# Modulation blocks moved between the turns ahead of the neighbourhood attention's keys, and one turn moved into the first key block

### What does this kernel compute?

```python
mod = silu(c) @ ada_w[1] + ada_b[1]            # the same for the context, from c_ctx
sh1, sc1, g1, sh2, sc2, g2 = split(mod, 6)     # parts 0 to 5; part 5 (g2) gates the MLP
x = layer_norm(ALPHA * x + g2 * mlp(h), ...)   # end of the first layer; the context likewise
h, hc = x * (1 + sc1) + sh1, ctx * (1 + sc1c) + sh1c     # second layer
q = h @ w_in[:, 0:D];  k = [h; hc] @ w_in[:, D:2*D];  v = [h; hc] @ w_in[:, 2*D:]
y = softmax(q k^T * scale + bias) v @ w_o
```

### What does the change do?

Three of the four blocks of modulation part 5, which stood one behind each of the four key blocks, now stand between the turns: behind the first, the second and the fourth row tile. The fourth stays behind the first key block. Only seven feature tiles are turned there; the eighth is turned within the first key block, ahead of its feature tile 3. The first key block is asked for ahead of all this, so that it stays ahead of the modulation blocks in the ring. ScalarE copies the modulation row out behind the second key tile and no longer behind the eighth.

```diff
-def features_by_tokens(name, col0, ntiles, n_tok, owner, mkblock, base=0, after=None, ready=None):
+def features_by_tokens(name, col0, ntiles, n_tok, owner, mkblock, base=0, after=None, ready=None, late=None):
...
                         if arriving and j == 0:
+                            if late and kt == 3:
+                                late()
                             pe.wait_ge(out_of(ready(kt)), emptied(ready(kt)))
...
-            def turn_normed(name, tiles):
+            def turn_normed(name, tiles, turned=KT, between=None):
                 per = 4 // tiles
                 for tt in range(tiles):
                     pe.wait_ge(x_ready.sem, x_ready.next())
-                    for u in range(KT // per):
+                    for u in range(turned // per):
                         o = open_unit(pe, (name, u), "dve") if tt == 0 else bank_of((name, u))
...
+                    if between:
+                        between(tt)
                 return lambda kt: (name, kt // per)
...
             wb = lambda *k: wblock(a["nat_w_in"][0], *k)
-            ready = turn_normed("h1", 4)
-            features_by_tokens("nk", D, KT, 2 * T, "act", wb, after=lambda b: modulation(1, 5, b), ready=ready)
+            ask_block(wb(0, KT, D, 2 * P))
+            fill = {0: 0, 1: 1, 3: 2}
+            ready = turn_normed("h1", 4, KT - 1, lambda tt: tt in fill and modulation(1, 5, fill[tt]))
+            last_turn = lambda: transposes(("h1", KT - 1), "dve", [X[:, tt, (KT - 1) * P:KT * P] for tt in range(4)])
+            features_by_tokens("nk", D, KT, 2 * T, "act", wb, after=lambda b: b == 0 and modulation(1, 5, 3), ready=ready, late=last_turn)
             features_by_tokens("nq", 0, KT, T, "act", wb)
...
             for t in range(KT):
                 act.wait_ge(psum_full.sem, filled(("nk", t)))
                 act_(nk[:, t, :], bank_of(("nk", t))).then_inc(act_out.sem, act_out.up())
-            mod_row(1, 5, 3)
+                if t == 1:
+                    mod_row(1, 5, 3)
```

### What does the profiler show before the change?

The page is one execution under the profiler, slowest core; times in us unless marked ns, Lnnn a source line. Parts: engine busy times, 40 slices in busy tenths (PEclk is TensorE's granted clock), DMA queues, the critical chain, the costliest instruction groups (busy, mean ns, idle before and its releaser), DMA issues.

```text
span 2698.6 us, 32512 instructions
## 1 busy us (share of the span) xinstructions
PE 2645.8 (98%) x13532; PEld 2144.1 (79%) x13532; DVE 1881.5 (70%) x2095; ACT 609.6 (23%) x1286; POOL 113.7 (4%) x90
## 2 busy tenths in 40 slices
PE   6999999999999999999999999999999999999999
PEld 3878778777777875899788888788888888878887
DVE  4566657755346558888876778787687677878766
ACT  2211111310211137212110332420021023342001
POOL 0000000000000012200000001010000000100000
PEclk8999999999999999999999999999999999999999
DMA  7432424344444543555555545355465554444653
GB/s 265 140 110 94 156 94 127 119 139 142 156 156 140 183 97 70 172 190 194 172 179 172 172 141 179 118 181 176 166 207 183 176 174 162 141 140 145 204 177 121
DMA packets 251618, 420.39 MB, mean 156 GB/s; under 512 B 35136, under 2 KB 92928, under 8 KB 251472
## 3 DMA queue, kind: packets, MB, share of 16 engines
q1 hardware_dynamic: 247968, 410.09, 46.3%
q0 software_dynamic: 2272, 5.07, 0.6%
q10 hardware_dynamic: 1232, 3.15, 0.3%
HBM read 417.22 MB, written 1.05 MB: 155 GB/s over the span
## 4 chain that ended last, share of the span: by engine, by line
PE 91%; DVE 4%; ACT 2%; issue 1%; DMA 1%; POOL 0%; ACTq 0%; DVEq 0%
PE psum L480 88%; PE psum L494 3%; DVE wgt_lo L1590 1%; DMA raw<-ada_w 1%; DVE wgt_hi L1588 1%; DVE psum L1920 0%; ACT n_prob_b L1090 0%; PE psum L753 0%; ACT xh L1090 0%; ACT L1090 0%; ACT W L1090 0%; DVE n_probT L1931 0%; DVE xl L1611 0%; DMA cst<-consts 0%; ACT psum L1090 0%
## 5 line engine op out<-in xcount | busy, mean ns | idle before, releaser
L1590 DVE TENSOR_TENSOR wgt_lo<-raw,wgt_hi 128x2048 fp32r<-128x2048 f32 (+2 forms) x344 | 771.7, 2243 | 11.8
L480 PE MATMUL psum<-wgt_hi,xh 128*128 128x512 f32 (+2 forms) x1840 | 707.7, 385 | 2.0 <-DVE xl L1599 1.4
L480 PE MATMUL psum<-wgt_hi,xl 128*128 128x512 f32 (+2 forms) x1840 | 699.9, 380 | 0.0
L480 PE MATMUL psum<-wgt_lo,xh 128*128 128x512 f32 (+2 forms) x1840 | 699.4, 380 | 0.0
L1588 DVE CAST wgt_hi<-raw 128x2048 fp32r<-128x2048 f32 (+2 forms) x344 | 411.7, 1197 | 278.1 <-PE psum L480 122.1
L480 PEld LDWEIGHTS psum<-wgt_hi,xh 128*128 128x128 f32 x1840 | 348.4, 189 | 76.6 <-issue 12.9
L480 PEld LDWEIGHTS psum<-wgt_hi,xl 128*128 128x128 f32 x1840 | 348.3, 189 | 66.9
L480 PEld LDWEIGHTS psum<-wgt_lo,xh 128*128 128x128 f32 x1840 | 348.6, 189 | 63.7
L480 PE MATMUL psum<-wgt_hi,yh 128*128 128x512 f32 x928 | 365.9, 394 | 1.5 <-DVE wgt_lo L1590 1.0
L480 PE MATMUL psum<-wgt_hi,yl 128*128 128x512 f32 x928 | 361.6, 390 | 0.0
L480 PE MATMUL psum<-wgt_lo,yh 128*128 128x512 f32 x928 | 361.4, 389 | 0.0
(11 more groups left out here) (217 smaller groups left out, 2074.9 us busy)
## 6 DMA issues: line engine op xcount, KB each, us to landing
raw<-mlp_w SPq DMA_DIRECT2D x64, 1024.0 KB, 5.3
raw<-w_in SPq DMA_DIRECT2D x60, 1024.0 KB, 5.0
raw<-ada_w SPq DMA_DIRECT2D x48, 1024.0 KB, 7.3
raw<-ffn_w_gate SPq DMA_DIRECT2D x40, 1024.0 KB, 5.1
raw<-ffn_w_up SPq DMA_DIRECT2D x40, 1024.0 KB, 5.1
raw<-ffn_w_down SPq DMA_DIRECT2D x40, 1024.0 KB, 5.0
raw<-ret_w_in SPq DMA_DIRECT2D x24, 1024.0 KB, 5.3
raw<-nat_w_in SPq DMA_DIRECT2D x12, 1024.0 KB, 6.2
```

The costliest lines, as they stand in the source:

```text
L480: return pe.matmul(o, l, r, start=start_, stop=stop, skip_group_check=True)
L1590: v.tensor_tensor(wgt_lo[:, s % RING, :size], r, wgt_hi[:, s % RING, :size], ALU.subtract).then_inc(split_done.sem, split_done.up())
```

### How fast was the old version?

| | |
|---|---|
| time, median of 3 runs (lowest to highest) | 2701.78 us (2701.16 to 2702.18) |
| the profiled execution: its time; its span | 2700.22 us; 2698.6 us |
| PE / PEld / DVE / ACT busy | 98% / 79% / 70% / 23% |
| chain that ended last, by engine | PE 91%, DVE 4%, ACT 2%, issue 1%, DMA 1% |
| granted clock of TensorE, mean | 0.993 |
| HBM | 155 GB/s over the span |

### What happened to the run time?

About level: a run takes 0.21% more time than it did.

| | before | changed |
|---|---|---|
| median (lowest to highest), 15 runs each | 2702.02 us (2699.89 to 2704.09) | 2708.18 us (2705.78 to 2710.21) |
| ratio, 95% interval | | 1.0021 (1.0014 to 1.0028) |
| the profiled execution's span | 2698.6 us | 2708.5 us |
| granted clock, mean | 0.993 | 0.989 |

The change made the kernel 6.2 us slower. The profiled execution of the changed kernel took 2710.21 us, the longest of its 15, and was already 2.9 us behind at the first turn (862.78 us against 859.92 in the earlier trace rows), in work that the change does not touch: the kernels of the experiments, with the same work ahead of it, make that turn between 858.93 and 860.62 us. Times within the stretch are therefore counted from the first turn in what follows.

A forecast was written before the change was run, and what follows sets the result against it. TensorE was taken as the limit except where it waits between the MLP and the keys. Later keys +4.7, late turns +0.5 and moved blocks -3.2 summed to +2.0 us: 2703.8 us predicted, range 2699.0 to 2706.5.

The forecast's parts named there:

- the split ahead of the first low part: VectorE, before the keys: second key block split first, 1.22 + 2.29 us; first key product near 873.4 us, not 868.7.
- what moving the blocks saves: Key products on TensorE: three modulation blocks of 1.06 us each leave the stream, so 3.2 us go.
- The late turn: Key products on TensorE: the eighth tile's four turns now stand within them and cost some 0.5 us.
- the slot of the second key block: Weight ring: modulation block 0 frees it at about 863.7 us; the load lands some 5.3 us later, near 869.1 us.
- the forecast start of the keys: First key product on TensorE: near 873.4 us instead of 868.7, +4.7 us, containing 0.9 us of delayed turns.
- the clock's loss unchanged: Stretch between MLP and keys: clock 0.83 over ten microseconds, about 1.7 us lost, the same after the change.
- the forecast sum: Whole change: +4.7 us later keys, +0.5 us late turns, -3.2 us moved blocks, giving +2.0 us.
- The other end of the forecast: Strongest alternative: split not ahead of the first low part, clock held; 0.9 + 0.5 - 3.2 - 1.7 = -3.5 us, 2698.3 us; no chance given.

The follow-up runs named there:

- the kernels of the experiments: Changed kernel with VectorE's split behind the low parts (2698.12 us) or fourth modulation block one key block later (2703.87 us); kernel before with only the early request (2705.84 us).
- the run where the clock stayed up: The changed kernel with VectorE's split of the second key block moved behind the eight low parts: 2698.12 us, ratio 0.9984 to the kernel before.

### Why the forecast had the cause and direction, but missed the size

**The main cause.** The change asks for the first key block ahead of the turns. VectorE splits weight blocks ahead of need, and ahead of each low part of the keys' operand its program splits up to one block more than had been asked for by then. With the first key block asked for early, that one block more was the second key block, and it had to be split before the first low part. That block's load could be issued only when a modulation block, used between the turns, had given up its slot in the ring. VectorE waited 5.68 us for the load and split for 3.5 us, while ScalarE's part of the operand lay ready; TensorE waited 9.56 us where it had waited 1.90. With only that split moved behind the low parts, the same kernel took 2698.12 us instead of 2708.18: the order on VectorE costs some 10 us, and turns a gain of 3.6 us (ratio 0.9984, 0.9975 to 0.9992) into a loss of 6.2 (1.0021, 1.0014 to 1.0028). With only the early request added to the kernel before, and no block moved, it took 2705.84 us against 2701.76, though the block had landed long before: that is the price of the split alone.

**Right: the split ahead of the first low part.** The forecast read from the order of VectorE's program that the second key block would be split first, and the trace has it: cast at 876.44 us, subtraction at 877.70, low part at 879.91. The Trainium skill, "PSUM — Partial Sum Buffer", section "Engine vs sequencer instructions", says that the queues of ScalarE, VectorE and GpSimd are strict FIFO; the trace agrees, as VectorE stood idle for 5.68 us in front of a low part whose high part had been written from 870.66 us on.

**Right: what moving the blocks saves.** Three modulation blocks were to take 3.2 us out of the key products. In the kernel before, a key block and the modulation block behind it take 12.11 us together (two such modulation blocks start at 893.53 and 905.64 us); 48 products at 0.227 us are 10.9, so each modulation block cost 1.2 us, a little more than its own 1.06. The late turn was to cost 0.5 us and costs 0.44: with the split moved behind the low parts the chain of waits has 0.44 us for it between the key products. These sizes were near enough.

**Wrong: the slot of the second key block.** The time ended above the upper end of the forecast range, 2706.5 us, and this is the step that failed first. The forecast said that the first of the moved modulation blocks, block 0, frees the slot into which the second key block is loaded, and put the load at 863.7 us with 5.3 us to land. It missed that the fourth modulation block is asked for directly behind the first key block's products, ahead of the second key block. The order of requests is then key block, four modulation blocks, key block, and in a ring of three slots each takes the slot of the one three places ahead of it: the fourth modulation block that of block 0, the second key block that of block 1. Its load was issued 5.79 us behind the first turn (868.57 - 862.78) instead of some 3.8, and took 7.84 us behind a modulation load issued 1.92 us earlier. That is 2.0 + 2.5 us, and the forecast start of the keys (4.7 us later than before) became 9.2 us later. With the fourth modulation block put one key block later the ring stood as the forecast had thought it: issue 3.87 us behind the first turn, cast 5.1 us after that, keys 4.5 us later than before. That kernel took 2703.87 us, 2.1 us above the kernel before, where the forecast sum was +2.0; the match is in part luck, as the interval of its ratio (0.9998 to 1.0016) includes no change, and its trace has only +0.7 us in this stretch.

**Wrong: the clock's loss unchanged.** The forecast left it at the 1.7 us of before (1.6 us by the first 18 key products: 5.81 us from the first start to the start of what follows, against 4.20 where the clock stayed up). The first 18 key products took 7.12 us in the changed kernel, behind a wait of 9.56 us, and 4.36 us in the run where the clock stayed up: 2.8 us lost. The loss does not follow the last wait alone: with the fourth modulation block one key block later that wait was 4.87 us, and the loss 1.6 us.

**The sum again.** Keys 9.2 us later; from there to the end of the queries 2.65 us shorter (72.37 against 75.02); together +6.5 us in the trace, +6.2 in the times (0.21% slower, 0.14 to 0.28, at the edge of the 0.2% beyond which the forecast had given a chance of 0.06). The forecast had 2.7 us there (3.2 less 0.5), and that it fits is luck: three blocks out gave 3.6 us, the turn took 0.4, the clock lost 1.2 us more than before, and 0.6 us came from a wait that the forecast did not have, TensorE's stop for ScalarE at the first attention scores, which is gone in the kernels with moved blocks. The other end of the forecast, 2698.3 us if the split did not stand ahead and the clock held, is near what the kernel with the split moved behind the low parts gave: 2698.12 us. Its traced execution had a granted clock of 1.00 over the ten microseconds in which the kernel before had 0.83; but that execution was the fastest of eleven and 4.8 us shorter than before in this stretch, where the forecast had 3.5; the median is 3.6 us faster.

### What carries over to other kernels?

When work is asked for earlier, look for every counter that is taken from the order of requests: here a look-ahead of one block silently came to mean the next block, and a helper engine waited in front of the operand that the whole core needed. Write the ring down slot by slot, in the order of the program's calls, before a load is put on a clock; callbacks behind a block count as requests too. Filling the gap with work did pay here, 3.6 us, but only once the engine that ends the gap kept its order.

### What did the runs show of the hardware?

- Work between the waits went with a clock that stayed at its upper level. Before, TensorE waited 1.74, 0.68, 0.16 and 1.90 us ahead of the keys, and a few products later the starts of products were 0.43 us apart instead of 0.23 (granted clock 0.83 in that window):

```profile
864.47 1.09 PE L614 MATMUL psum<-cst,X 128*128 128x128 f32 x8 [0.68 <-DVE X L1715]
...
865.72 1.09 PE L614 MATMUL psum<-cst,X 128*128 128x128 f32 x8 [0.16 <-DVE X L1715]
...
872.21 0.63 PE L480 MATMUL psum<-xl,wgt_hi 128*128 128x512 f32 x1
...
872.64 0.63 PE L480 MATMUL psum<-xh,wgt_lo 128*128 128x512 f32 x1
```

With modulation blocks between the turns, and the split behind the low parts, the waits were 1.83 and 1.01 us, the starts stayed 0.23 us apart, and the window had 1.00. The two spacings are the levels of 1.2 and 2.4 GHz. The waits became shorter in sum and the work between them more, and no run tells which of the two counted. The Trainium skill, "TensorE: Matmul & The Clock Gate", section "Wait — 56ns, not 53.3ns?", gives 426.7 ns from start to start at 512 columns for the lower clock; the trace agrees with 0.42 to 0.43 us (products that start at 881.31 and 881.73 us in the changed kernel).

- The same 1 MB load took 7.84 us with another 1 MB load issued 1.92 us ahead of it (and a third 2.7 us behind it), and at most 5.1 us from issue to the cast that waited for it where it was issued first and the other 1.92 us behind it.
